# First feed-forward block as seven half-size block products, with sums kept in PSUM and gated values in DRAM

## The edit

The first product is cut into 2 by 2 blocks: the 1024 input channels in two halves, the 1024 tokens in two halves, and the two columns of blocks are the gate part and the linear part of the weights. Each 128-wide hidden tile f (22 of them) then takes seven products of 512 channels by 512 tokens (`A11` to `S4`) in place of eight, on sums and differences of blocks of the tokens (made once) and of the weights (four VectorE operations for each f). Running sums stay in PSUM: a bank is copied to another by ScalarE and the next product adds onto it. Two results are finished by VectorE additions. The 256 context tokens are computed as before, in halves of the channels, and carry two more columns which hold the shift vectors; their products become biases of the gate and linear parts, so the shift is no longer added to the tokens. The reciprocal norm is multiplied in by the matmul that turns the tokens, and the gain by the operations that make the operands.

The gated values and four sums of them go to DRAM (`g_scr`, `gc_scr`). After all 22 tiles the second product runs by itself: first the context (44 weight blocks), then seven products of 11 steps, each of 4 token tiles by 512 columns, on sums of weight blocks that VectorE makes in SBUF. The products by the late modulation weights move from GpSimd to VectorE and go on through f 20. The DFT of four token tiles runs within the last of the seven products, and the weight strips of the mixer are loaded once all seven are done.

```diff
--- before.py
+++ after.py
+NF = FF // P
+BLOCKS = 8
+RING_N = 6
+BITS = CTX + 2
+STEPS = NF // 2
+E2 = BLOCKS * NF
+E2P = E2 + 2 * NF
+END2 = E2P + 7 * STEPS
...
+A11, N2, A12, S3, S1, A22, S4 = range(7)
+WR_OF = (0, 0, 2, 1, 0, 2, 3)
...
+ORD = (0, 1, 2, 3, 6, 7, 4, 5)
+DFT_AFTER = (5, 6, 8, 10)
...
+        g_scr = nc.dram_tensor("g_scr", [7, P, STEPS * NT], F32).ap()
...
+        def bank_of(f):
+            return (0, 1, 2) if f % 2 == 0 else (3, 4, 5)
...
+        def block(b):
+            if b < E2:
+                f, s = divmod(b, BLOCKS)
+                t, h = ((ra, 0), (ru, 0), (ra, 0), (ra, 1), (ru, 0), (ra, 0), (ra, 1), (ru, 1))[s]
+                return half_k(t[f % 2], h)
+            if b < E2P:
+                n, h = divmod(b - E2, 2)
+                return wr[:, 2 * (n // STEPS) + h, n % STEPS, :]
+            q, i = divmod(b - E2P, STEPS)
+            return wr[:, WR_OF[q], i, :]
...
+            def g_save(f):
+                i, s = f // 2, f % 2
+                sp.wait_ge(g_made, 3 * (f + 1))
+                w = slice(i * NT, (i + 1) * NT)
+                sp.dma_start(g_scr[2 if s else 0, :, w], g[s][:, 0:NT]).then_inc(g_saved[s], 16)
+                if s:
+                    sp.dma_start(g_scr[5, :, w], g[s][:, NT:SEQ]).then_inc(g_saved[s], 16)
+                pos = i + STEPS * s
+                sp.dma_start(gc_scr[:, pos * CTX:(pos + 1) * CTX], g[s][:, SEQ:SEQ + CTX]).then_inc(g_saved[s], 16)
+            def sum_save(i, n):
+                q, buf = ((3, 2), (4, 0), (1, 1), (6, 2))[n]
+                sp.wait_ge(gs_made, 4 * i + n + 1)
+                sp.dma_start(g_scr[q, :, i * NT:(i + 1) * NT], gs[buf][:, :]).then_inc(gs_saved[buf], 16)
...
+            def product(f, o, b, bank, start):
+                s = b % RING_N
+                for k in range(4):
+                    if f == 0:
+                        pe.wait_ge(op_lo, 4 * o + k + 1)
+                    mm = three(ps[:, bank, :], wH[s][:, k * P:(k + 1) * P], wL[s][:, k * P:(k + 1) * P],
+                               opH[o][:, k, :], opL[o][:, k, :], start and k == 0, True, True)
+                return mm
...
+            def context_half(b, h, bank, start):
+                s = b % RING_N
+                for k in range(4):
+                    mm = three(ps[:, bank, 0:BITS], wH[s][:, k * P:(k + 1) * P], wL[s][:, k * P:(k + 1) * P],
+                               ctxH[:, 4 * h + k, :], ctxL[:, 4 * h + k, :], start and k == 0, True, True)
+                return mm
...
+            for f in range(NF):
+                X, Y, Z = bank_of(f)
+                b = BLOCKS * f
+                pe.wait_ge(lo_set, b + 1)
+                if f >= 2:
+                    pe.wait_ge(silu_a, 2 * (f - 2) + 1)
+                product(f, A11, b, X, True)
+                if f == 0:
+                    pe.wait_ge(ctx_lo, KD + 1)
                 else:
...
+                    pe.wait_ge(silu_a, 2 * f)
+                    if turns_before(f):
+                        pe.wait_ge(late_set, turns_before(f))
+                context_half(b, 0, BANK_A, True).then_inc(used, 1)
+                pe.wait_ge(lo_set, b + 2)
+                if f > 0:
+                    pe.wait_ge(g_made, 3 * f)
+                context_half(b + 1, 0, BANK_U, True).then_inc(used, 1)
+                pe.wait_ge(lo_set, b + 3)
+                pe.wait_ge(y_out, 3 * f + 1)
+                product(f, N2, b + 2, Y, False).then_inc(used, 1)
+                pe.wait_ge(lo_set, b + 4)
+                product(f, A12, b + 3, X, False)
+                context_half(b + 3, 1, BANK_A, False).then_inc(used, 1)
+                pe.wait_ge(lo_set, b + 5)
+                pe.wait_ge(y_out, 3 * f + 2)
+                product(f, S3, b + 4, Y, False).then_inc(used, 1)
+                pe.wait_ge(lo_set, b + 6)
+                if f >= 2:
+                    pe.wait_ge(z_out, 2 * (f - 1))
+                product(f, S1, b + 5, Z, True).then_inc(used, 1)
+                if late_of(f):
+                    late_turn(f)
+                if f == NF - 1:
+                    pe.wait_ge(vec_set, 2)
+                    pe.wait_ge(silu_a, 2 * NF)
+                    pe.wait_ge(late_set, 2 * (NMOD - NEARLY))
+                    pe.transpose(ps[:, BANK_A, TURN_AT:TURN_AT + P], vecs[:, :], ident[:, :]).then_inc(vec_turned, 1)
+                pe.wait_ge(lo_set, b + 7)
+                pe.wait_ge(y_out, 3 * f + 3)
+                product(f, A22, b + 6, Y, False).then_inc(used, 1)
+                pe.wait_ge(lo_set, b + 8)
+                pe.wait_ge(z_out, 2 * f + 1)
+                product(f, S4, b + 7, Z, False)
+                context_half(b + 7, 1, BANK_U, False).then_inc(used, 1)
...
+                        if plain:
+                            mm = pe.transpose(out, x_in[:, t, kk * P:(kk + 1) * P], ident[:, :])
+                        else:
+                            mm = pe.matmul(out, x_in[:, t, kk * P:(kk + 1) * P], dg[:, t, :], start=(k == 0), stop=True, skip_group_check=True)
...
+            def out_step(q, i):
+                b, v = E2P + STEPS * q + i, G_CTX + G_PER * q + i // 2
+                bank = 0 if q in (1, 3, 5) else 4
+                pe.wait_ge(lo_set, b + 1)
+                if i % 2 == 0:
+                    pe.wait_ge(g_lo_set, v + 1)
+                if i == 0 and q == 0:
+                    pe.wait_ge(silu2, NF)
+                    pe.wait_ge(z_out, 2 * NF)
+                    pe.wait_ge(silu_a, 2 * NF)
+                    pe.wait_ge(g_made, 3 * NF)
+                    pe.wait_ge(vec_copied, 1)
+                if i == 0 and q in (3, 4, 5):
+                    pe.wait_ge(slot_made, 4 * (q - 2))
+                if i == 0 and q == 6:
+                    pe.wait_ge(z_mul, 4)
+                s = b % RING_N
+                for tt in range(4):
+                    if i == 0 and q == 1:
+                        pe.wait_ge(y_out, 3 * NF + tt + 1)
+                    gw = slice((i % 2) * NT + tt * P, (i % 2) * NT + (tt + 1) * P)
+                    mm = three(ps[:, bank + tt, :], gH[v % 3][:, gw], gL[v % 3][:, gw], wH[s][:, :], wL[s][:, :], i == 0 and q in (0, 4), True, True)
+                mm.then_inc(used, 1)
...
+                    if b < E2 and b % BLOCKS == 1:
+                        f = b // BLOCKS
+                        b11, b12, b22 = half_k(ra[f % 2], 0), half_k(ru[f % 2], 0), half_k(ru[f % 2], 1)
+                        dve.tensor_tensor(b12, b22, b12, ALU.subtract).then_inc(t_made, 1)
+                        dve.wait_ge(t_made, 4 * f + 1)
+                        dve.scalar_tensor_tensor(b11, b12, -1.0, b11, ALU.mult, ALU.subtract).then_inc(t_made, 1)
+                    if b < E2 and b % BLOCKS == 3:
+                        f = b // BLOCKS
+                        n2, b21, b22 = half_k(ra[f % 2], 0), half_k(ra[f % 2], 1), half_k(ru[f % 2], 1)
+                        dve.wait_ge(t_made, 4 * f + 2)
+                        dve.tensor_tensor(b21, b21, n2, ALU.add).then_inc(t_made, 1)
+                        dve.tensor_tensor(n2, b22, n2, ALU.add).then_inc(t_made, 1)
...
+            def sum_difference(i):
+                dve.wait_ge(g_made, 3 * (2 * i + 1))
+                if i > 0:
+                    dve.wait_ge(gs_saved[2], 16 * 2 * i)
+                dve.tensor_tensor(gs[2][:, :], g[0][:, 0:NT], g[0][:, NT:SEQ], ALU.subtract).then_inc(gs_made, 1)
+            def sums_of(i):
+                dve.wait_ge(g_made, 3 * (2 * i + 2))
+                if i > 0:
+                    dve.wait_ge(gs_saved[0], 16 * i)
+                    dve.wait_ge(gs_saved[1], 16 * i)
+                dve.tensor_tensor(gs[0][:, :], g[0][:, NT:SEQ], g[1][:, NT:SEQ], ALU.add).then_inc(gs_made, 1)
+                dve.wait_ge(gs_made, 4 * i + 2)
+                dve.tensor_tensor(gs[1][:, :], g[0][:, 0:NT], gs[0][:, :], ALU.subtract).then_inc(gs_made, 1)
+                dve.wait_ge(gs_made, 4 * i + 3)
+                dve.wait_ge(gs_saved[2], 16 * (2 * i + 1))
+                dve.tensor_tensor(gs[2][:, :], g[1][:, 0:NT], gs[1][:, :], ALU.add).then_inc(gs_made, 1)
...
+                act.wait_ge(used, b + 1)
+                act.activation(ps[:, Y, :], ps[:, X, :], ACT.Copy).then_inc(y_out, 1)
...
+                dve.wait_ge(used, b + 6)
+                dve.wait_ge(y_out, 3 * f + 3)
+                dve.tensor_tensor(u3[:, :], ps[:, Z, :], u3[:, :], ALU.add).then_inc(z_out, 1)
...
+                dve.wait_ge(used, b + 8)
+                dve.wait_ge(y_out, 3 * f + 2)
+                dve.tensor_tensor(u2[:, :], ps[:, Z, :], u2[:, :], ALU.add).then_inc(z_out, 1)
+                dve.wait_ge(z_out, 2 * f + 2)
+                dve.wait_ge(bias_out, 2 * f + 2)
+                dve.wait_ge(silu_a, 2 * f + 1)
+                dve.scalar_tensor_tensor(g[z][:, 0:NT], u2[:, :], bias_u[:, 0:1], g[z][:, 0:NT], ALU.add, ALU.mult).then_inc(g_made, 1)
+                dve.wait_ge(z_out, 2 * f + 1)
+                dve.wait_ge(silu2, f + 1)
```

(196 more changed lines are left out.)

1293 lines of the change are left out of this document (632 added, 661 removed).

## The program it belongs to

```python
def adaln_norm(x, g, mod, base):
    h = rms_norm(x, g)
    return h * (1.0 + mod_vec(mod, base + 1)) + mod_vec(mod, base)

def swiglu(h, w_in, w_out):
    hu = h @ w_in
    a, u = hu[..., :D_FF], hu[..., D_FF:]
    return (jax.nn.silu(a) * u) @ w_out

def macaron_ffn(x, mod, base, g, w_in, w_out):
    h = adaln_norm(x, g, mod, base)
    return x + 0.5 * mod_vec(mod, base + 2) * swiglu(h, w_in, w_out)
...
        x = macaron_ffn(x, mod_lat, 0, g_ffn1[layer], w_ffn1_in[layer], w_ffn1_out[layer])
        ctx = macaron_ffn(ctx, mod_ctx, 0, g_ffn1[layer], w_ffn1_in[layer], w_ffn1_out[layer])
```

## The kernel as it stood

| what | before |
|---|---|
| time, median of 3 runs | 1377.66 us (1376.83 to 1378.62) |
| span of the profiled execution, slowest core (core 6) | 1392.6 us |
| spans of all cores in that execution | 1363.5 to 1392.6 us |
| mean granted TensorE clock, core 6 / core 2 | 0.942 / 0.979 |
| PE busy | 1323.2 us, 95% |
| VectorE busy | 734.5 us, 53% |
| ScalarE busy | 405.8 us, 29% |
| GpSimd busy | 357.5 us, 26% |
| granted clock at 120 to 200, 200 to 300, 300 to 400 us | 0.90, 0.80, 0.88 |
| granted clock from 400 to 1080 us | 1.00 |
| DMA traffic, mean over the span | 150.31 MB, 108 GB/s |

### One profiled run, no edit

One profiled execution on the slowest core, in us unless ns is written; L12 is line 12 of the kernel. 1 busy time (PEld: TensorE's weight loads), 2 busy tenths in 40 slices (PEclk: granted clock), 3 DMA queues, 4 the chain that ended last, 5 costly groups with the idle time before them and its releaser, 6 DMA issues.

```text
span 1392.6 us, 16398 instructions; the slowest of 8 cores (1363.5 to 1392.6 us)
## 1 busy us (share of the span) xinstructions
PE 1323.2 (95%) x6790; PEld 1117.2 (80%) x6790; DVE 734.5 (53%) x919; ACT 405.8 (29%) x580; POOL 357.5 (26%) x169
## 2 busy tenths in 40 slices
PE   5989899999999999999999999999999897988997
PEld 3377788888888888888888888888888796866886
DVE  3378635535435334354342524324358937778776
ACT  4272011011021120111111111120246426667664
POOL 1159145135360723608100000005524400000000
PEclk9899978788999999999999999999999999998887
DMA  8414213223322312313111112112310643459994
GB/s 285 145 58 140 61 47 106 61 60 105 88 97 76 121 56 92 95 61 121 46 31 46 32 46 76 46 61 76 91 47 31 198 137 93 132 166 312 311 322 145
DMA packets 98093, 150.31 MB, mean 108 GB/s; under 512 B 5062, under 2 KB 57668, under 8 KB 98020
## 3 DMA queue, kind: packets, MB, share of 16 engines
q1 hardware_dynamic: 97748, 148.65, 34.5%
q0 software_dynamic: 272, 0.61, 0.2%
HBM read 148.70 MB, written 0.54 MB: 107 GB/s over the span
## 4 chain that ended last, share of the span: by engine, by line
PE 79%; DVE 9%; DMA 6%; ACT 3%; issue 2%; SPq 1%; POOL 0%; DVEq 0%; ACTq 0%
PE ps L617 24%; PE ps L619 24%; PE ps L618 24%; DMA strip<-in_w_ffn_out_dram 3%; DVE wlo L1516 3%; PE ps L714 2%; DMA x_in<-in_ctx_dram 1%; ACT whi L1135 1%; DMA strip<-in_w_ffn_in_dram 1%; PE ps L905 1%; DVE late_acc L1452 1%; PE ps L641 1%; DVE afterHl L1550 1%; DMA raw<-in_w_ffn_in_dram 1%; DVE tn L1371 1%
## 5 line engine op out<-in xcount | busy, mean ns | idle before, releaser
L617 PE MATMUL ps<-Hh,whi 128*128 128x512 f32 (+1 forms) x720 | 290.1, 403 | 7.8 <-DVE wlo L1348 4.3
L618 PE MATMUL ps<-Hl,whi 128*128 128x512 f32 (+1 forms) x720 | 288.4, 401 | 0.0
L619 PE MATMUL ps<-Hh,wlo 128*128 128x512 f32 (+1 forms) x720 | 288.3, 400 | 0.0
L1348 DVE TENSOR_TENSOR wlo<-raw,whi 128x1024 fp32r<-128x1024 f32 x66 | 98.4, 1492 | 240.4 <-ACT whi L1048 240.3
L617 PEld LDWEIGHTS ps<-Hh,whi 128*128 128x128 f32 x720 | 141.2, 196 | 37.0 <-DVE wlo L1348 4.7
L1516 DVE TENSOR_TENSOR wlo<-strip,whi 128x1024 fp32r<-128x1024 f32 x118 | 150.1, 1298 | 34.5 <-ACT whi L1135 33.6
L619 PEld LDWEIGHTS ps<-Hh,wlo 128*128 128x128 f32 x720 | 140.9, 196 | 29.3
L618 PEld LDWEIGHTS ps<-Hl,whi 128*128 128x128 f32 x720 | 141.2, 196 | 27.6
L617 PE MATMUL ps<-whi,gH 128*128 128x512 f32 x352 | 142.0, 403 | 5.4 <-DVE acc L1497 5.0
L1048 ACT ACTIVATE whi<-raw 128x1024 fp32r<-128x1024 f32 x66 | 69.4, 1051 | 248.5 <-PE ps L619 238.0
L618 PE MATMUL ps<-wlo,gH 128*128 128x512 f32 x352 | 140.9, 400 | 0.0
(11 more groups left out here) (289 smaller groups left out, 2252.1 us busy)
## 6 DMA issues: line engine op xcount, KB each, us to landing
late_w<-in_w_ada_dram SPq DMA_DIRECT2D x56, 512.0 KB, 4.4
raw<-in_w_ffn_in_dram SPq DMA_DIRECT2D x44, 512.0 KB, 4.2
strip<-in_w_ffn_in_dram SPq DMA_DIRECT2D x44, 512.0 KB, 14.4
strip<-in_w_in_dram SPq DMA_DIRECT2D x32, 512.0 KB, 5.2
raw<-in_w_ffn_out_dram SPq DMA_DIRECT2D x22, 512.0 KB, 3.6
strip<-in_w_ffn_out_dram SPq DMA_DIRECT2D x22, 512.0 KB, 12.2
ada<-in_w_ada_dram SPq DMA_DIRECT2D x16, 512.0 KB, 13.0
x_in<-in_x_dram SPq DMA_DIRECT2D x8, 512.0 KB, 8.5
```

What stands on the lines that cost most here:

```text
L617: pe.matmul(out, lh, rh, start=start, stop=False, skip_group_check=shared)
L618: pe.matmul(out, lh, rl, start=False, stop=False, skip_group_check=shared)
L619: return pe.matmul(out, ll, rh, start=False, stop=stop, skip_group_check=shared)
L1348: dve.tensor_tensor(wlo[p % 2][:, :], raw[p % 2][:, :], whi[p % 2][:, :].bitcast(F32), ALU.subtract).then_inc(panel_split, 1)
```

## Expected

TensorE was taken to bound the kernel where the change acts. 1377.7 us less 90 for removed matmuls plus 27 of added costs gave 1315, less about 3 for slower-clock stretches: 1312 us, range 1285 to 1345.

## Measured

The kernel now needs 5.5% more time.

| what | before | after |
|---|---|---|
| time, median | 1378.14 us (1376.83 to 1383.07, 4 runs) | 1455.1 us (1452.21 to 1458.2, 4 runs) |
| ratio to the kernel before | | 1.0549, 95% interval 1.0522 to 1.0576 |
| span of core 1, granted clock over it | 1372.0 us, 0.973 | 1447.0 us, 0.915 |
| core 1: first product begins | 70 us | 84 us |
| core 1: last matmul of the second product begins | 1053 us | 1102 us |

The change makes the kernel slower by 5.5%. Stages are compared on core 1, whose clock before was that of most cores; the table ahead of the prediction showed core 6. In some executions one die or both ran at a lower clock and took longer; they are left out of all ratios. About 49 us are lost by the end of the feed-forward block (14 of them before its first product), though it has 396 matmuls fewer, and 26 us behind it.

What follows compares the result with a forecast made beforehand.

Steps and rivals of the forecast that it cites:

- The removed matmuls: Both products: 396 matmuls of 512 columns fewer, at 0.227 us worth 90 us, all on TensorE's path.
- VectorE fits at 70%: First product, each hidden tile: VectorE's added work takes about 17.5 us against TensorE's 24.9 us, so it fits.
- Hand-overs between the seven products: Copies of banks: about 10 us of short waits, a copy having only 1.4 us of context matmuls to hide behind.
- Late turns: Turns of the late modulation sums, matmuls of two columns: 3 us more.
- The first tile: Start of the first product: it has to wait for seven split operands, some 5 us.
- The turn into the second product: Between the two products: a wait for weights and gated values out of DRAM, 4 us.
- The tail: After the last product, with four DFT tiles and strips that load late: 5 us more lost than before.
- The strongest way to a slower kernel: Hand-overs stop TensorE at each of seven products, some 5 us per tile, 110 us, near 1400 us; slower: chance 0.05.

Runs made afterwards that it cites:

- the run with two loads: Changed kernel with each of the two late weight slots loaded once and reused, all VectorE products and 14 turns kept (wrong sums): 1338.07 us, ratio 0.969.

## Looking back

### Why the prediction was wrong

The forecast was 1312 us, 66 us faster; measured were 1455.1 us, 77 us slower than before (ratio 1.0549).

**The main cause.** The late modulation is a set of sums over weights that are loaded while the first product runs. The change gave all of its products to VectorE. VectorE, which also makes all that TensorE needs, now stands still in its own queue until a 256 KB load has landed (52 waits, 102.5 us in all on core 1), and a load is issued only when one of two slots is free. So the sum is late each time that TensorE wants to turn it (8 or 16 matmuls of two columns). Fourteen times TensorE pauses, 2.4 to 9.3 us and 72.6 us in sum; it runs at 1.2 GHz for 3 to 6 us afterwards, another 30.7 us over full pace; and the turns themselves take 31.2 us instead of 17.5. With the same reads issued at the same places, but from the third on sent to DRAM, and with VectorE not waiting for them, the kernel took 1335.9 us, 119 us less. With only one load for each slot it took 1338.1 us. The three parts account for it: from the first matmul of the first product to the first of the second, core 1 needs 720.4 us in the changed kernel and 604.0 us in the run that sends the reads to DRAM, 116.4 us less, against 117.0 us for pauses, half pace and slower turns.

**The removed matmuls: right in size.** 396 matmuls at 0.227 us were to save 90 us. In the run where VectorE does not wait, two tiles of the first product last 52.3 us with a turn of 1.7 us in them, so 25.3 us a tile against 24.9 forecast (84 times 0.227 and 48 times 0.12 us give 24.8). TensorE has no pause there.

**"VectorE fits at 70%": the step that failed.** The busy time was right (18.1 us in the tile looked at, 17.5 forecast). But a share of busy time says nothing on an engine that waits in order. I priced the late operations at 0.65 us each (they took 0.75) and left out their loads. Before, GpSimd did the greater part of that work, and not all of it as the text on the kernel before has it: VectorE had 24 of the 80 products. GpSimd waited for the same weights too, for about 50 us by the page, and VectorE for 10.5 us on core 1, but no pause of TensorE stands at a turn in that profile. The forecast should have asked of each operation that was moved what it waits for, and who stands behind it. Eight loads in one tile through two slots are four trips in a row. With the median of 3.7 us to landing, 0.76 us for the operation and some 0.5 us to the next issue, that is 20 us as an estimate; the turn is 18 us into the tile (five products of 12 matmuls at 0.227 us and three context halves of 12 at 0.12 us). That estimate gives a pause of 2 us; the eight pauses measured in such tiles are 4.6 to 9.3 us, so the trip alone, at median landing times, does not explain their size. The price of a load was at hand: the page before has 4.4 us to landing for the loads of 512 KB.

By the Trainium skill, page "DMA: Bandwidth & Descriptors", section "Anatomy of one DMA — SWDGE (gpsimd) path", a transfer on GpSimd's path takes some 2.0 us plus its bytes over 436 GB/s, so 2.6 us for 256 KB, as an estimate. With the loads issued by GpSimd the shortest took 2.8 us, the median 3.4 and the longest 8.6; as the sync engine issued them in the changed kernel it was 2.5, 3.7 and 7.0 us. So the estimate comes near the shortest only, and the longer ones count.

**Where the loads' delay came from.** With the loads issued by GpSimd, free of the sync engine's order, the kernel took 1429.8 us, 25 us less, and the pauses fell from 72.6 to 55.0 us. With a third slot in tiles 13 to 20, which take eight loads each, their pauses fell from 55.5 to 26.9 us in the trace; the five times scattered from 1417.8 to 1498.5 us, too much for a ratio. Moving the turn alone to the end of the tile gave 1413.6 us, and the pause moved to the product that needs VectorE's next addition (52.7 us). How the pauses divide between slots and landing times behind other transfers was not separated further and stays open.

**Hand-overs between the seven products: 10 us forecast, none measured.** No pause of over 0.7 us stands before a product from 150 to 760 us but at the turns. In the second product a single wait of 3.1 us stands at the copy of its banks.

**Late turns: 3 us more forecast.** Both kernels turn with 160 matmuls of two columns. They took 17.3 us before, in seven turns, 17.5 us in 14 turns where VectorE has nothing to wait for, and 31.2 us in the changed kernel, each behind a pause. So the forecast term is nothing without the waits and 14 us with them.

**The first tile: 5 us forecast, 14 measured ahead of it and 7.9 in it.** The first product starts at 84 us instead of 70, and a pause of 7.9 us follows in it; before, the first pair had pauses of 5.0 and 4.3 us. TensorE waits 16.1 us for a copy of the modulation row. This copy stands in VectorE's queue behind the making of operands, and that behind 9.7 us of waiting for a store of the context: the same fault once more.

**The turn into the second product: 4 us forecast, 21 measured** on core 1 (pauses of 6.3, 6.4 and 8.4 us: the turn of the vectors, the first gated values, and values and weights out of DRAM). The chain has a DRAM load of 8.03 us and a store of a gated sum of 12.04 us there.

**The tail: 5 us forecast, about 20 measured.** From the last matmul of the second product to the end it takes 345 us instead of 319. Two more of the eight DFT tiles fall into it; at 24 matmuls of 256 columns and 0.12 us they are worth 6 of these 26 us. TensorE's pauses are not what grew (38.2 us against 37.6): there are 52 other small matmuls more, and the same 674 matmuls of 512 columns take 8.6 us longer, at a granted clock of 0.75 to 0.80 from 1300 us on, where it was 0.90 to 0.93 in the last 122 us before. Why the clock was lower there was not tested.

With the late waits gone the kernel is at 1336 us, inside the forecast's range and 24 us over its centre. On core 1 of that run (1333.5 us against 1372.0 before) the block from its first product to its last matmul of the second gains 78 us, where 76 were forecast (the turn into the second product cost more, the hand-overs and the turns less). The first product starts 15.5 us later and the tail is 24 us longer, where 5 and 5 were forecast; there the difference lies. The strongest way to a slower kernel was named wrongly: not the hand-overs at the seven products but the loads on which VectorE waits.

### What to carry to other kernels

When work moves from an idle engine to one that feeds TensorE, price its waits along with its operations: an in-order engine at 50% busy can still hold everything that is queued behind a load. Count the loads that one stage has to take through its slots, times the landing time among the other transfers, against the time to the first reader. And add to each pause of TensorE the half pace behind it, here 2.2 us for each (30.7 over 14), and the turn behind it, here 1 us more for each (31.2 less 17.5, over 14).

### What was not expected of the hardware

Pauses of only 2.4 us, each with a turn of two-column matmuls behind it, were enough to bring TensorE to 1.2 GHz for 3 to 6 us; with the loads issued by GpSimd a pause of 0.8 us and a turn of 1.8 us were enough. The same turns of 8 or 16 matmuls without a pause (0.9 and 1.7 us) were not: with the reads sent to DRAM the granted clock was 1.00 on all eight cores between 150 and 660 us. In the kernel before, three turns had 32 such matmuls (3.5 us) without a pause ahead of them, and half pace followed each on core 1:

```profile
262.95 1.93 PE L645 MATMUL ps<-ones,late_acc 128*128 128x2 f32 x16
264.74 0.48 PE L617 MATMUL ps<-Hh,whi 128*128 128x512 f32 x1
...
266.18 0.63 PE L619 MATMUL ps<-Hh,wlo 128*128 128x512 f32 x1
```

Core 6, the one shown before, had besides that a granted clock of 0.80 from 200 to 300 us with TensorE busy throughout. And 28 MB more of reads and as much of writes than in the run with two loads, at a DMA share of 0.50, left TensorE's pace untouched.
